# First modulation by quarters of the features, two row tiles of the first weights as whole-row blocks, and a third buffer for the next modulation part

## The chip, the cores and the metric

The kernel runs as one program on all 8 cores of one Trainium2 chip: cores 0 to 3 are one die, cores 4 to 7 the other. The metric is the device time of the slowest core in microseconds (us). The engines of a core are named as in the profile: PE (TensorE, matmul; PEld is its weight load), DVE (VectorE), ACT (ScalarE), POOL (GpSimd) and SP (SyncE, which here only issues DMAs). All transfers of a core run on 16 DMA engines; those that SP issues are queue q1, those of POOL queue q0.

## What is computed

Two sequences go through a trunk of two layers (width 1024). Each core pads its sequence to 512 tokens. Cut to what matters here, the reference does this at the start of the first layer:

```python
mod = silu(c) @ w_mod[0] + b_mod[0]                    # c: 1024, w_mod[0]: 1024 x 6144
sh1, sc1, g1, sh2, sc2, g2 = split(mod, 6)
h = rmsnorm(x, norm1_g[0]) * (1 + sc1) + sh1           # x: T x 1024
z = h @ even_w_in[0]                                   # aq, ak, av, bq, bk, bv, bg, blr
# bq, bk (256 columns each) and blr (32) feed gated linear attention, whose values are bv (512)
# aq, ak, av (512 each) feed differential attention
```

After the mixer come the SwiGLU half of layer 0, and layer 1 with another mixer and its SwiGLU half.

## The kernel before

All matmuls of the trunk are fp32 work made of three passes: a weight tile is split into a high part (ACT copies it to a rounded type, `w_hi`) and a rest (DVE subtracts, `w_lo`), the activations likewise (`hs_hi`, `hs_lo`), and PE multiplies high by high, high by rest and rest by high. Every weight therefore goes from a DMA (`raw`) through ACT, then DVE, to PE. There is no scheduler: each engine runs a list that the code writes out, and semaphores tie the lists together. The order of the lists sets everything.

The start of the program, which the change rewrites:

- SP loads `x_rows`, then for each of the 8 row tiles k of `w_mod[0]` the columns of the first half of the features (`first_mod_columns(0, k)`: 512 columns of the shift and 512 of the scale, 512 KB, tile `wide`), with the small constants between them, then the first four row tiles of the 512 columns of bq and bk (`bqk_halves(0)`, four transfers of 256 KB in runs of 512 B), `low_raw`, then the second half of the columns and of the weights. Behind these stand the loads of `bv0` (the values), the copy of `x` to memory (`x_kept`, semaphore `x_spilled`), three masks, and the loads of `aq0`.
- PE transposes `x`, multiplies silu(c) by the columns (`modulate_first`, L1073: 4 column groups of 32 rows, each an fp32 product), turns the resulting row into columns (`turn_rows`, L1081), and then runs `start_units` (L1234): for each row tile k the products of the 4 units `bqk0` and the unit `lowrank0`, 15 matmuls of 512 columns. It runs k = 0 to 3 with the second half of the columns spread behind k = 0, 1 and 2, turns again, and runs k = 4 to 7.
- Between a turn and the first matmul behind it stand: ACT copies the row out of PSUM (`mod_row`, L1956, ahead of the turn), DVE adds the bias (L2378) and makes the gain (L2362), ACT makes `hs_hi` (L1965), DVE `hs_lo` (L2497) and the rests of the weights (L2291).
- PE goes on with `bv0` (L1132: two units of 4 token tiles, 24 matmuls of 256 columns each), then with `aq0` and `ak0` (L1170). The unit `bv0` writes the PSUM banks 0 to 3; bank 0 is used ahead of it by the third `bqk0` unit, and ACT empties the banks in the order `low` (L1873), `z_b` 0 to 3 (L1851).
- While it runs `bv0` and `aq0`, PE also multiplies the next part of the modulation (3072 columns, 16 pieces `half_raw` of 768 KB, L1102). POOL loads the pieces into 2 buffers (`half_loads`, L961): the first two after `x_spilled`, each later one when the piece two before it has been used.
- Beside this ACT and DVE compute the gates of the linear attention, in four rounds. In ACT's list the rounds (L2009 to L2021) are woven between the takes of `bv0`'s tiles out of PSUM (`z_bv`, L1859), and all of it stands behind the high parts of `aq0`'s weights (L1779). In DVE's list the rounds (L2660 to L2679) stand behind the rests of `aq0`'s weights (L2309).

The buffers of `aq0`'s weights are those of `bqk0`, so SP waits with each of `aq0`'s loads until PE has finished the `bqk0` unit there.

## Time and profile before

| | us |
|---|---|
| median of the runs | 1000.28 |
| lowest run | 998.52 |
| profiled execution, its own time | 1001.67 |
| its span, slowest core (core 6) | 999.9 |
| span of the next slowest core (core 0) | 999.2 |
| span of the fastest core (core 5) | 984.3 |

The profiled execution took 1.77 us more than its span, and 1.39 us more than the median. PE is busy for 922.4 us of the span (92%), DVE for 648.6 us, ACT for 426.6 us; the transfers average 164 GB/s over the span, but 246 GB/s in its first 140 us. All times within the span are counted from its start.

### The profile page before, as it was taken

To read this page: it belongs to the slowest core of one execution; us is meant where nothing else is said; L and a number is where in the kernel's file an instruction comes from. 1 tells how busy PE (TensorE), PEld (TensorE's weight loads), DVE (VectorE), ACT (ScalarE), POOL (GpSimd) and SP (SyncE) were. 2 spreads that over 40 slices of the span, in tenths; PEclk is the share of its full clock that TensorE was granted. 3 is DMA by queue.
4 is the path that set the end of the run, shared out by engine and by line. 5 is a ranking of instruction groups with operands and counts; after the bars stand their busy time and mean duration, and the time that the engine had idled before them with its cause. 6 is when DMAs were issued, how large, how long until landed. Compare 5 with 4: busy or idle time off the path is not lost.

```text
span 999.9 us, 13118 instructions; the slowest of 8 cores (984.3 to 999.9 us)
## 1 busy us (share of the span) xinstructions
PE 922.4 (92%) x4981; PEld 740.1 (74%) x4981; DVE 648.6 (65%) x1103; ACT 426.6 (43%) x729; POOL 103.3 (10%) x138
## 2 busy tenths in 40 slices
PE   4889989998999898999999999999998899879995
PEld 3567657887766687787888888888886788758874
DVE  4446535325787797787768786332679864579976
ACT  4335522224667552231123322222545554567764
POOL 3001010000000001111111111000008500100000
PEclk9889999999999999999999999999999999979999
DMA  9988661104011546777777774332330550699994
GB/s 262 272 252 251 201 214 57 43 9 127 17 38 43 137 121 177 231 218 203 213 212 229 210 230 139 97 90 64 100 127 2 169 190 11 219 302 301 306 298 183
DMA packets 158039, 164.13 MB, mean 164 GB/s; under 512 B 9761, under 2 KB 134882, under 8 KB 157722
## 3 DMA queue, kind: packets, MB, share of 16 engines
q1 hardware_dynamic: 146706, 117.49, 40.1%
q0 software_dynamic: 11264, 45.82, 14.6%
q8 instruction: 40, 0.66, 0.3%
q14 instruction: 21, 0.17, 0.1%
q10 hardware_dynamic: 8, 0.00, 0.0%
HBM read 160.63 MB, written 2.64 MB: 163 GB/s over the span
## 4 chain that ended last, share of the span: by engine, by line
PE 62%; DVE 16%; DMA 10%; ACT 5%; issue 4%; SPq 3%; DVEq 0%; ACTq 0%
PE bank L1170 33%; PE bank L1132 6%; PE bank L1687 4%; DVE w_lo L2309 3%; PE bank L1234 3%; DMA late_raw<-in_w_mod 3%; PE bank L1706 2%; ACT w_hi L1779 2%; DVE late_acc L2346 2%; PE bank L1439 1%; DMA wide<-in_w_mod 1%; PE bank L1459 1%; DMA raw<-in_odd_w_in 1%; PE bank L1307 1%; PE bank L1526 1%
## 5 line engine op out<-in xcount | busy, mean ns | idle before, releaser
L2309 DVE TENSOR_TENSOR w_lo<-raw,w_hi 128x1024 fp32r<-128x1024 f32 (+2 forms) x134 | 157.0, 1189 | 76.6 <-ACT w_hi L1779 76.3
L1779 ACT ACTIVATE w_hi<-raw 128x1024 fp32r<-128x1024 f32 (+2 forms) x136 | 131.1, 987 | 84.7 <-DMA raw<-in_ffn_w_gu 64.3
L1170 PE MATMUL bank<-hs_hi,w_hi 128*128 128x512 f32 x416 | 165.1, 397 | 2.1 <-DVE hs_lo L2526 1.8
L1170 PE MATMUL bank<-hs_lo,w_hi 128*128 128x512 f32 x416 | 162.1, 390 | 0.0
L1170 PE MATMUL bank<-hs_hi,w_lo 128*128 128x512 f32 x416 | 162.0, 389 | 0.0
L1132 PE MATMUL bank<-w_hi,hs_hi 128*128 128x256 f32 x320 | 97.8, 305 | 2.6 <-ACT z_b L1851 2.1
L1170 PEld LDWEIGHTS bank<-hs_hi,w_hi 128*128 128x128 f32 x416 | 78.1, 188 | 25.1 <-issue 5.4
L1132 PE MATMUL bank<-w_lo,hs_hi 128*128 128x256 f32 x320 | 91.7, 287 | 0.0
L1132 PE MATMUL bank<-w_hi,hs_lo 128*128 128x256 f32 x320 | 91.6, 286 | 0.0
L1170 PEld LDWEIGHTS bank<-hs_hi,w_lo 128*128 128x128 f32 x416 | 78.1, 188 | 16.6
L1170 PEld LDWEIGHTS bank<-hs_lo,w_hi 128*128 128x128 f32 x416 | 78.2, 188 | 15.0
L2346 DVE SCALAR_TENSOR_TENSOR late_acc<-late_raw,c_cols,late_acc 128x512 f32<-128x512 f32 x98 | 73.6, 751 | 21.5 <-DMA late_raw<-in_w_mod 18.8
L2328 DVE TENSOR_TENSOR piece_lo<-piece_raw,piece_hi 128x1024 fp32r<-128x1024 f32 x66 | 77.8, 1220 | 7.7 <-ACT piece_hi L1805 7.6
L971 POOL DMA_DIRECT2D late_raw<-in_w_mod x56 | 39.8, 712 | 337.7 <-DVE late_acc L2346 210.6
L1132 PEld LDWEIGHTS bank<-w_hi,hs_hi 128*128 128x128 f32 x320 | 62.3, 195 | 14.7 <-issue 10.6
L1805 ACT ACTIVATE piece_hi<-piece_raw 128x1024 fp32r<-128x1024 f32 x66 | 66.7, 1054 | 11.9 <-DMA piece_raw<-in_ffn_w_gu 8.5
L1170 PE MATMUL bank<-act_hi,w_hi 128*128 128x512 f32 x176 | 69.6, 396 | 1.9 <-DVE act_lo L2641 1.9
L1994 ACT ACTIVATE act_hi<-prod 128x512 fp32r<-128x512 f32 x22 | 13.9, 632 | 133.8 <-DVE prod L2638 128.5
L1170 PE MATMUL bank<-act_lo,w_hi 128*128 128x512 f32 x176 | 69.3, 393 | 0.0
L1170 PE MATMUL bank<-act_hi,w_lo 128*128 128x512 f32 x176 | 69.1, 393 | 0.0
L1132 PEld LDWEIGHTS bank<-w_lo,hs_hi 128*128 128x128 f32 x320 | 62.5, 195 | 0.2
L1132 PEld LDWEIGHTS bank<-w_hi,hs_lo 128*128 128x128 f32 x320 | 62.4, 195 | 0.0
(379 smaller groups left out, 1640.9 us busy)
## 6 DMA issues: line engine op xcount, KB each, us to landing
late_raw<-in_w_mod POOLq DMA_DIRECT2D x56, 512.0 KB, 5.0
raw<-in_ffn_w_gu SPq DMA_DIRECT2D x88, 256.0 KB, 4.1
piece_raw<-in_ffn_w_gu SPq DMA_DIRECT2D x88, 256.0 KB, 9.4
half_raw<-in_w_mod POOLq DMA_DIRECT2D x16, 768.0 KB, 5.6
piece_raw<-in_ffn_w_down SPq DMA_DIRECT2D x22, 512.0 KB, 9.6
wide<-in_w_mod SPq DMA_DIRECT2D x16, 512.0 KB, 11.2
raw<-in_ffn_w_down SPq DMA_DIRECT2D x32, 256.0 KB, 4.2
raw<-in_even_w_in SPq DMA_DIRECT2D x24, 256.0 KB, 8.0
```

The costliest lines, as they stand in the source:

```text
L971: pool.dma_start(late_raw[m % 2][:], src).then_inc(mod_loaded[m % 2], 16)
L1132: last = mm(out, stationary[a], moving[b], start=(k == 0 and n == 0), stop=(k == K - 1 and n == 2))
L1170: last = mm(out_of(u), wk[a], operand(o, k), start=(k == 0 and n == 0), stop=(k == u.ks - 1 and n == 2))
L1234: last = mm(out_of(u)[0:width, :], wk[a], (h_hi, h_lo)[o][:, k, :], start=(k == 0 and n == 0), stop=(k == KD - 1 and n == 2))
L1687: last = mm(bank[own_banks[i]][:], (n_hi, n_lo)[a][:, k, :], weights[:, q], start=(k == 0 and n == 0), stop=(k == KD - 1 and n == 2))
L1706: return mm(bank[4 + m][:], (own_act_hi, own_act_lo)[a][i % 2][:, f, :], weights[:, m * WIDE:(m + 1) * WIDE], start=(i == 0 and f == 0 and ...
L1779: fn(hi, r, ACT.Copy).then_inc(hi_ready, 1)
L1805: fn(piece_hi[j % HI_RING][:], piece_raw[j % RAW_RING][:], ACT.Copy).then_inc(hi_ready, 1)
L1994: fn(act_hi[:, j, :], prod[:], ACT.Copy).then_inc(act_hi_ready, 1)
L2309: v.tensor_tensor(lo, r, hi.bitcast(F32), ALU.subtract).then_inc(lo_ready, 1)
L2328: v.tensor_tensor(piece_lo[j % RAW_RING][:], piece_raw[j % RAW_RING][:], piece_hi[j % HI_RING][:].bitcast(F32), ALU.subtract).then_inc(lo_ ...
L2346: ins = v.scalar_tensor_tensor(acc, late_raw[m % 2][:, kk, :], c, acc, ALU.mult, ALU.add)
```

## The change

The columns of the first modulation come in four quarters of the features instead of two halves: a transfer is 256 columns of the shift and 256 of the scale (256 KB), a product has 128 columns, a turn is one transpose, and `start_units(q)` runs the two row tiles k = 2q and 2q + 1. The weights of `bqk0` come as whole rows: one transfer of 128 rows by 512 columns (2 KB runs) for each row tile, two for each quarter, and ACT and DVE split one row tile at a time. Within a row tile PE goes by passes (all 5 units high by high, then high by rest, then rest by high), except for the last one, which goes by units. The products of quarter q + 1 run in two blocks of four, behind each of the two row tiles of quarter q.

Further: PE's transposes of `x` run without products between them, and all products of the first quarter behind them; the loads of `bv0` wait for the second product of the last quarter, and the second unit's load stands behind `x_kept`; `bqk0` 0 to 3 use the banks 0, 1, 3, 6, and ACT takes `z_b` 0 and 1 ahead of `low`; `half_raw` has three buffers, the third of which waits for `lowrank0`; the first six uses of `half_raw` stand half a token tile later within `bv0`. The core of the diff (left out: renamed semaphores, the plumbing of counters):

```diff
-        half_raw = [at(f"half_raw{b}", Z + (9 + 6 * b) * KB, [P, MOD_HALF]) for b in range(2)]
+        half_raw = [at(f"half_raw{b}", Z + kb * KB, [P, MOD_HALF]) for b, kb in enumerate((9, 15, 40))]
...
-        START_BANKS = {("bqk0", 0): 1, ("bqk0", 1): 3, ("bqk0", 2): 0, ("bqk0", 3): 6, ("lowrank0", 0): 2}
-        START_TAKEN = {("lowrank0", 0): 1, **{("bqk0", n): 2 + n for n in range(4)}}
+        START_BANKS = {("bqk0", 0): 0, ("bqk0", 1): 1, ("bqk0", 2): 3, ("bqk0", 3): 6, ("lowrank0", 0): 2}
+        START_TAKEN = {("bqk0", 0): 1, ("bqk0", 1): 2, ("lowrank0", 0): 3, ("bqk0", 2): 4, ("bqk0", 3): 5}
...
+
+        def start_weights(k):
+
+            return [tensor[:, k, :] for tensor in (bqk_raw, bqk_hi, bqk_lo)]
+
+        def start_loaded(k):
+
+            return raw_loaded[phase["bqk0"][k % 4].first], 16 * (k // 4 + 1)
+        HALVES = QUARTERS
         BEFORE_ODD, ALL_NORMED = 2 * KD, KD
 
...
-            ("bv0", 0, (1, 3, 5, 7)), ("bv0", 1, (1, 3, 5, 7)),
+            ("bv0", 0, (2, 4, 6)), ("bv0", 1, (0, 2, 4, 5, 7)),
...
             def first_mod_columns(a, k):
 
                 if a:
-                    sp.wait_ge(block_loaded[k], 16)
-                src = w["w_mod"][0, k * P:(k + 1) * P, 0:MOD_FIRST].rearrange("p (s h c) -> p s h c", s=2, h=2)[:, :, a, :]
-                sp.dma_start(wide[k][:, a * D:(a + 1) * D].rearrange("p (s c) -> p s c", s=2), src).then_inc(block_loaded[k], 16)
...
+                    sp.wait_ge(block_loaded[k], 16 * a)
+                src = w["w_mod"][0, k * P:(k + 1) * P, 0:MOD_FIRST].rearrange("p (s q c) -> p s q c", s=2, q=QUARTERS)[:, :, a, :]
+                sp.dma_start(wide[k][:, a * MOD_QUARTER:(a + 1) * MOD_QUARTER].rearrange("p (s c) -> p s c", s=2), src
+                             ).then_inc(block_loaded[k], 16)
+
+            def bqk_rows(k):
+
+                loaded, count = start_loaded(k)
+                if count > 16:
+                    sp.wait_ge(loaded, 16)
+                sp.dma_start(bqk_raw[:, k, :], w["even_w_in"][0, k * P:(k + 1) * P, 1536:2048]).then_inc(loaded, 16)
...
-            bqk_halves(0)
+            bqk_rows(0)
             columns("lowrank0", src, 3072, NARROW_E)
-            for k in range(KD):
-                first_mod_columns(1, k)
-            bqk_halves(1)
-            sp.wait_ge(mod_full, HALF_DONE + 2)
-            columns("bv0", src, 2048)
+            bqk_rows(1)
+            for a in range(1, QUARTERS):
+                for k in range(KD):
+                    first_mod_columns(a, k)
+                for k in (2 * a, 2 * a + 1):
+                    bqk_rows(k)
+            sp.wait_ge(mod_full, (QUARTERS - 1) * QUARTER_DONE + 2)
+            columns("bv0", src, 2048, only=phase["bv0"][0])
             sp.wait_ge(tr_free, KD)
             sp.dma_start(x_kept, x[:].rearrange("p k t -> p (k t)")).then_inc(x_spilled, 16)
+            columns("bv0", src, 2048, only=phase["bv0"][1])
             for dst, src_mask in masks:
                 sp.dma_start(dst, src_mask).then_inc(masks_loaded, 16)
             columns("aq0", src, 0)
...
             def half_loads():
                 for m in range(2 * KD):
                     c = MOD_FIRST + m // KD * MOD_HALF
-                    if m >= 2:
-                        pool.wait_ge(half_used, m - 1)
-                    pool.dma_start(half_raw[m % 2][:], w["w_mod"][0, m % KD * P:(m % KD + 1) * P, c:c + MOD_HALF]
-                                   ).then_inc(half_loaded[m % 2], 16)
+                    if m == 2:
+                        pool.wait_ge(group_full, phase["lowrank0"][0].g1)
+                    if m >= 3:
+                        pool.wait_ge(half_used, m - 2)
+                    pool.dma_start(half_raw[m % 3][:], w["w_mod"][0, m % KD * P:(m % KD + 1) * P, c:c + MOD_HALF]
+                                   ).then_inc(half_loaded[m % 3], 16)
...
-            pool.wait_ge(mod_full, HALF_DONE + KD)
+            pool.wait_ge(mod_full, (QUARTERS - 1) * QUARTER_DONE + KD)
             pool.wait_ge(x_spilled, 16)
             half_loads()
...
-                    last = mm(bank[4][32 * c:32 * c + 32, 0:UNIT], c_pad[:, k, :], wide[k][:, a * D + c * UNIT:a * D + (c + 1) * UNIT],
+                    last = mm(bank[4][32 * c:32 * c + 32, 0:P], c_pad[:, k, :],
+                              wide[k][:, a * MOD_QUARTER + c * P:a * MOD_QUARTER + (c + 1) * P],
                               start=(k == 0), stop=(k == KD - 1))
                 pe.wait_ge(row_taken, a + 1)
-                for m in range(2 * a, 2 * a + 2):
-                    last = transpose(bank[5][:, m * P:(m + 1) * P], mod_row[:, m * P:(m + 1) * P], ident[:])
-                last.then_inc(mod_full, 1)
+                transpose(bank[5][:, a * P:(a + 1) * P], mod_row[:, a * P:(a + 1) * P], ident[:]).then_inc(mod_full, 1)
...
-            def start_units(h):
-
+            def start_units(q):
 
                 us = phase["bqk0"] + phase["lowrank0"]
-                for k in range(h * KD // 2, (h + 1) * KD // 2):
-                    pe.wait_ge(h_ready, k + 1)
-                    for u in us:
-                        if k % (KD // 2) == 0 and (h == 0 or u.name == "bqk0"):
-                            weights_split(u, h)
-                        if k == 0 and u.name == "lowrank0":
-                            pe.wait_ge(cols_done, 1)
-                        width = P if u.name == "bqk0" else NARROW_E
-                        wk = [slot_of(wt, u)[:, k * width:(k + 1) * width] for wt in (w_hi, w_lo)]
-                        for n, (a, o) in enumerate(((0, 0), (0, 1), (1, 0))):
-                            last = mm(out_of(u)[0:width, :], wk[a], (h_hi, h_lo)[o][:, k, :],
-                                      start=(k == 0 and n == 0), stop=(k == KD - 1 and n == 2))
-                        if k == KD - 1:
+                passes = (0, 0), (0, 1), (1, 0)
+
+                def product(u, k, n):
+
+                    a, o = passes[n]
+                    if u.name == "bqk0":
+                        out, wk = out_of(u), (bqk_hi, bqk_lo)[a][:, k, u.n * P:(u.n + 1) * P]
+                    else:
+                        out, wk = out_of(u)[0:NARROW_E, :], slot_of((w_hi, w_lo)[a], u)[:, k * NARROW_E:(k + 1) * NARROW_E]
+                    return mm(out, wk, (h_hi, h_lo)[o][:, k, :], start=(k == 0 and n == 0), stop=(k == KD - 1 and n == 2))
+
+                for k in (2 * q, 2 * q + 1):
+                    pe.wait_ge(hi_ready, start_split(k))
+                    pe.wait_ge(h_hi_ready, k + 1)
+                    if k < KD - 1:
+                        for n in range(3):
+                            if n == 1:
+                                pe.wait_ge(h_ready, k + 1)
+                            if n == 2:
+                                pe.wait_ge(lo_ready, start_split(k))
+                            for u in us:
+                                if k == 0 and u.name == "lowrank0" and n != 1:
+                                    pe.wait_ge(cols_done, 1)
+                                    pe.wait_ge((hi_ready, None, lo_ready)[n], LOW_SPLIT)
+                                product(u, k, n)
+                    else:
+                        pe.wait_ge(h_ready, k + 1)
+                        pe.wait_ge(lo_ready, start_split(k))
+                        for u in us:
+                            for n in range(3):
+                                last = product(u, k, n)
                             last.then_inc(group_full, 1)
-                    for j in ((0, 1), (2, 3, 4), (5, 6, 7), ())[k] if h == 0 else ():
-                        modulate_first(1, j)
+                    if q + 1 < QUARTERS:
+                        for j in range(k % 2 * KD // 2, (k % 2 + 1) * KD // 2):
+                            modulate_first(q + 1, j)
...
-                if f == 3:
-                    modulate_first(0, 0)
+                if f == 4:
                     norm_rows(0)
-                if f == 5:
-                    modulate_first(0, 1)
-            for k in range(2, KD):
+            pe.wait_ge(lam_made, 4)
+            for k in range(KD):
                 modulate_first(0, k)
...
-            start_units(0)
-            turn_rows(1)
-            start_units(1)
+            pe.wait_ge(tr_free, KD)
+            for q in range(QUARTERS):
+                turn_rows(q)
+                start_units(q)
...
             def first_norm():
 
-                us = phase["bqk0"]
                 for f in range(KD):
-                    if f % (KD // 2) == 0:
-                        a = f // (KD // 2)
-                        act.wait_ge(mod_full, a * HALF_DONE + KD)
-                        fn(mod_row[:, a * UNIT:(a + 1) * UNIT], bank[4][:, 0:UNIT], ACT.Copy).then_inc(row_taken, 1)
-                        for u in us if a else us[:1]:
-                            split_half(u, a)
-                        act.wait_ge(mod_ready, a + 1)
-                    if f == 1:
-                        for u in us[1:]:
-                            split_half(u, 0)
-                        split_low()
+                    q = f // 2
+                    if f % 2 == 0:
+                        act.wait_ge(mod_full, q * QUARTER_DONE + KD)
+                        fn(mod_row[:, q * P:(q + 1) * P], bank[4][:, 0:P], ACT.Copy).then_inc(row_taken, 1)
+                        act.wait_ge(mod_ready, q + 1)
                     act.wait_ge(scaled_ready, f + 1)
                     last = fn(h_hi[:, f, :], scaled_x[:, f, :], ACT.Identity,
                               scale=gain[0][0][:, f, 0:1], bias=mod[0][:, SH1 + f, 0:1])
                     last.then_inc(h_hi_ready, 1)
+                    if f % 2 == 0:
+                        split_start(f)
+                        if f == 0:
+                            split_low()
+                        split_start(f + 1)
...
-            take_low(phase["lowrank0"][0])
             act.wait_ge(x_spilled, 16)
             mix = mix_even()
             for u in phase["bqk0"]:
+                if u.n == 2:
+                    take_low(phase["lowrank0"][0])
                 take_features(lambda n: z_b[:, n, :], lambda n: B_K ** -0.5 if n < 2 else 1.0)(u)
...
                 for f in range(KD):
-                    if f % (KD // 2) == 0:
-                        first_mods(f // (KD // 2))
-                        dve.wait_ge(mod_ready, f // (KD // 2) + 1)
-                        if f:
-                            dve.wait_ge(h_ready, f - 1)
-                        shifted(f)
-                    if f == 1:
-                        split_low()
-                    if (f + 1) % (KD // 2):
+                    if f % 2 == 0:
+                        first_mods(f // 2)
+                        dve.wait_ge(mod_ready, f // 2 + 1)
                         if f:
                             dve.wait_ge(h_ready, f)
+                        shifted(f)
                         shifted(f + 1)
                     dve.wait_ge(h_hi_ready, f + 1)
                     dve.wait_ge(first_shift, f + 1)
                     v.tensor_tensor(h_lo[:, f, :], normed[f % 2][:], h_hi[:, f, :].bitcast(F32), ALU.subtract).then_inc(h_ready, 1)
-                    if f % (KD // 2) == 0:
-                        for u in phase["bqk0"]:
-                            split_half(u, f // (KD // 2))
-                    if f == KD // 2 - 1:
+                    split_start(f)
+                    if f == 0:
+                        split_low()
+                    if f == 1:
+                        first_scale(6, KD)
+                    if f == 3:
                         make_bands()
```

Two places show what moves. PE, around the second turn; L1073 and L1091 are the products of the modulation columns, L1081 and L1099 the turn, L1234 and L1249 the products of the first units, and brackets name the semaphores waited for. Before, around the only turn in the middle:

```order
L1234 MATMUL bank<-hs_hi,low_hi 32x512
L1234 MATMUL bank<-hs_lo,low_hi 32x512
L1234 MATMUL bank<-hs_hi,low_lo 32x512
L1081 MATMUL bank<-ident,mod_row 128x128 [waits row_taken]
L1081 MATMUL bank<-ident,mod_row 128x128
L1234 MATMUL bank<-hs_hi,w_hi_56 128x512 [waits lo_ready,h_ready]
```

And now, at the first of its three turns in the middle:

```order
L1091 MATMUL bank<-wide_161,c_pad 32x128 [waits block_loaded6]
L1091 MATMUL bank<-wide_161,c_pad 32x128 x3
L1091 MATMUL bank<-wide_162,c_pad 32x128 [waits block_loaded7]
L1091 MATMUL bank<-wide_162,c_pad 32x128 x3
L1099 MATMUL bank<-ident,mod_row 128x128 [waits row_taken]
L1249 MATMUL bank<-hs_hi,bqk_hi 128x512 [waits h_hi_ready,hi_ready]
```

Before, 15 matmuls stand between the last column product and the turn; now the turn comes right behind the last column product, and the matmul behind it waits for the high parts alone.

SP, from the last weights of the first units to the first loads of `aq0`. Before:

```order
L878 DMA raw_52<-in_even_w_in 128x4x128 [waits raw_loaded3]
L807 DMA raw_52<-in_even_w_in 128x4x256 [waits mod_full]
L807 DMA raw_52<-in_even_w_in 128x4x256 x3
L894 DMA x_kept<-x 128x4096 [waits tr_free]
L896 DMA key_mask<-in_masked 128x512
L896 DMA own_mask<-in_own 128x4
L896 DMA valid_cols<-in_valid_columns 128x4
L807 DMA raw_52<-in_even_w_in 128x4x128 [waits group_full]
```

Now:

```order
L890 DMA bqk_raw<-in_even_w_in 128x512 [waits raw_loaded3]
L822 DMA raw_52<-in_even_w_in 128x4x256 [waits mod_full]
L822 DMA raw_52<-in_even_w_in 128x4x256
L909 DMA x_kept<-x 128x4096 [waits tr_free]
L822 DMA raw_52<-in_even_w_in 128x4x256 x2
L912 DMA key_mask<-in_masked 128x512
L912 DMA own_mask<-in_own 128x4
L912 DMA valid_cols<-in_valid_columns 128x4
L822 DMA raw_52<-in_even_w_in 128x4x128 [waits group_full]
```

Half of `bv0`'s load has moved behind `x_kept`, and the `mod_full` that the first half waits for is now reached in the third quarter of the first units instead of behind their first row tile.

## Rows read from the trace of the kernel before

**Rows 1.** Span and granted clock of the slowest core.
```profile
core 6: 999.9 us, clock 0.980
```

**Rows 2.** Chain of waits of core 6 in order of time: start us, us, what.
```profile
12.58 13.55 DMA wide<-in_w_mod
...
30.62 5.46 PE bank L1234 x15
...
40.76 1.43 PE bank L1073 x24
...
47.26 3.67 PE bank L1234 x15
...
54.01 14.20 PE bank L1234 x54
...
75.52 5.84 DMA raw<-in_even_w_in
...
108.78 3.01 PE bank L1170 x12
```

**Rows 3.** PE's waits, core 6, 60 to 160 us: us, times, longest.
```profile
PE bank L1102 <- DMA half_raw<-in_w_mod: 3.6, 2, 2.8
PE bank L1132 <- ACT z_b L1851: 2.1, 1, 2.1
PE bank L1170 <- ACT z_bv L1859: 0.3, 1, 0.3
```

**Rows 4.** PE's waits, core 3, the same stretch.
```profile
PE bank L1338 <- ACT kd_tok L2000: 4.1, 1, 4.1
```

**Rows 5.** Timeline of core 6 around the turn in the middle.
```profile
47.33 0.38 ACT L1956 ACTIVATE mod_row<-bank 128x256 f32<-128x256 f32 x1 [14.26 <-PE bank L1073]
47.61 2.45 ACT L1759 ACTIVATE w_hi<-raw 128x512 fp32r<-128x512 f32 x4
...
50.76 0.38 PE L1081 MATMUL bank<-ident,mod_row 128*128 128x128 f32 x2
51.25 0.17 DVE L2378 TENSOR_TENSOR mod<-bank,b_cols 128x8 f32<-128x8 f32 x1 [12.32 <-PE bank L1081]
51.45 0.16 DVE L2362 SCALAR_TENSOR_TENSOR gain<-mod,v_cols 128x4 f32<-128x4 f32 x1
51.65 0.81 ACT L1965 ACTIVATE hs_hi<-scaled_x,mod,gain 128x512 fp32r<-128x512 f32 x1 [1.59 <-DVE gain L2362]
```

**Rows 6.** PE's timeline, core 6: last transposes, a small product, first matmul of bv0.
```profile
19.73 1.09 PE L1332 MATMUL bank<-ident,x_rows 128*128 128x128 f32 x8
...
22.19 0.38 PE L1608 MATMUL bank<-lam_s,ones 1*128 1x1 f32 x2
...
71.67 0.38 PE L1132 MATMUL bank<-w_hi,hs_hi 128*128 128x256 f32 x1 [2.11 <-ACT z_b L1851]
```

**Rows 7.** Stretches of core 6: busy us by engine, PEclk, DMA share, GB/s.
```profile
60.00:64.00 4.00, 4.00 (x19) 3.06 (x18) 0.78 (x1) 0.00 (x0) 0.00 (x0) 1.00 0.79 246
64.00:68.00 4.00, 4.00 (x19) 3.04 (x18) 0.00 (x0) 0.00 (x0) 1.10 (x2) 1.00 0.21 40
...
72.00:76.00 4.00, 4.00 (x23) 4.00 (x22) 2.36 (x2) 2.29 (x4) 0.00 (x0) 0.57 1.05 305
...
132.00:136.00 4.00, 1.58 (x11) 0.83 (x12) 0.83 (x1) 2.21 (x3) 0.40 (x1) 1.00 0.74 303
```

**Rows 8.** POOL's and SP's timeline, core 6: issue of half_raw, of aq0's weights.
```profile
64.57 1.10 POOL L961 DMA_DIRECT2D half_raw<-in_w_mod  x2 [55.35 <-DMA x_kept<-x]
...
66.84 3.54 SPq L807 DMA_DIRECT2D raw<-in_even_w_in  x4
```

**Rows 9.** SP's DMA queue, core 6, 68 to 72 us: packets, MB, share of the engines.
```profile
q1 hardware_dynamic: 12, 0.01, 1.0%
```

**Rows 10.** ACT's timeline: last of aq0's high parts, core 6 and core 3.
```profile
81.39 1.06 ACT L1779 ACTIVATE w_hi<-raw 128x1024 fp32r<-128x1024 f32 x1 [1.19 <-DMA raw<-in_even_w_in]
...
83.20 1.06 ACT L1779 ACTIVATE w_hi<-raw 128x1024 fp32r<-128x1024 f32 x1 [0.62 <-DMA raw<-in_even_w_in]
```

More of the change, by code:

```diff
@@ L467, in build @@
             if u.name == "bqk0":
-                u.piece0, u.rest = u.n, [("dve", u.n + 1), ("dve", 4 + 1 + u.n + 1)]
                 continue
             if u.name == "lowrank0":
-                u.piece0, u.rest = 4, [("dve", 4 + 1)]
-                unit_pieces = rests["dve"] = 2 * 4 + 1
+                unit_pieces = rests["dve"] = KD + 1
                 continue
@@ L644, in build @@
         row_taken = sem("row_taken")
-        half_loaded = [sem(f"half_loaded{b}") for b in range(2)]
+        half_loaded = [sem(f"half_loaded{b}") for b in range(3)]
         half_used = sem("half_used")
@@ L1752, in _, with split_start @@
             splits = [phase["bv0"][0].i, 0]
-            def split_half(u, h):
-                act.wait_ge(raw_loaded[u.first], 16 * (h + 1))
-                r, hi, _ = unit_parts(u, 0)
-                q = slice(h * SLOT // 2, (h + 1) * SLOT // 2)
-                fn(hi[:, q], r[:, q], ACT.Copy).then_inc(hi_ready, 1)
+            def split_start(k):
+                act.wait_ge(*start_loaded(k))
+                r, hi, _ = start_weights(k)
+                fn(hi, r, ACT.Copy).then_inc(hi_ready, 1)
             def split_low():
@@ L2162, in _ @@
             table("exp_ln")
[L2163 to L2164 removed]
+            act.wait_ge(lam_made, 2)
+            fn(lam_s[0:1, 0:2], lam_s[0:1, 0:2], ACT.Exp).then_inc(lam_made, 1)
             table("sqrt")
@@ L2373, in first_mods @@
             def first_mods(a):
-                dve.wait_ge(mod_full, (a + 1) * HALF_DONE)
-                place = lambda columns: columns.rearrange("p (s h c m) -> p s h c m", s=2, h=2, c=2)[:, :, a, :, :]
+                dve.wait_ge(mod_full, (a + 1) * QUARTER_DONE)
+                place = lambda columns: columns.rearrange("p (s q c) -> p s q c", s=2, q=QUARTERS)[:, :, a, :]
                 last = v.tensor_tensor(place(mod[0][:, 0:2 * KD, 0]),
-                                       bank[5][:, a * UNIT:(a + 1) * UNIT].rearrange("p (m s c r) -> p s c m r", m=2, s=2, c=2)[:, :, :, :, 0],
+                                       bank[5][:, a * P:(a + 1) * P].rearrange("p (s c r) -> p s c r", s=2, c=2)[:, :, :, 0],
                                        place(b_cols[:, 0:2 * KD]), ALU.add)
-                gains(last, 0, KD + a * KD // 2, KD + (a + 1) * KD // 2)
+                gains(last, 0, KD + 2 * a, KD + 2 * a + 2)
             def half_steps(u, slot):
@@ L2458, in first_root, with first_scale @@
                     v.tensor_scalar(rstd_diag[:, t, :], ident[:], mean_sq[:, t:t + 1], None, ALU.mult).then_inc(rdiag_ready, 1)
-            def first_scale():
+            def first_scale(f0, f1):
                 dve.wait_ge(rstd_full, TILES)
-                for f in range(KD):
+                for f in range(f0, f1):
                     dve.wait_ge(tr_free, f + 1)
```

71 lines of the change are left out of this document (31 added, 40 removed).

## The prediction

> **What bounds the kernel now.** I read the spans by core first: core 6 is the slowest with 999.9 us [rows 1], and core 0 has 999.2 by the table above, so what is worked out on core 6 must not make another core the slowest. Then the chain of waits, in the first 140 us alone, since every instruction that moves stands there. It begins with a transfer: the columns of the first half land at 26.13 (12.58 + 13.55). From 30.62 it is PE in the first units, with one hole of about 3 us before 54.01; PE ends them at 69.56, 2.11 before `bv0`'s first matmul at 71.67 [rows 6]. Before that end the chain has left PE for a stretch that is not PE's: the weights of `aq0`, asked for as the units finish, land at 81.36 (75.52 + 5.84), and from there the chain goes through ACT and DVE to PE's first matmul of `aq0` at 108.78 [rows 2]. PE's own waits seem to contradict this: between 60 and 160 us it waits 2.1 us for the take of `z_b`, 3.6 us for `half_raw`, and only 0.3 us for ACT's take of `z_bv` [rows 3]. Both are right: PE's path and the path through `aq0`'s weights, ACT and DVE arrive within 0.3 us of each other. Core 3 shows what that means. Its last high part of `aq0` starts 1.8 us later than core 6's (83.20 against 81.39) [rows 10], and its PE waits 4.1 us for an ACT operation of the gates [rows 4]. So from the landing of `aq0` to PE's `aq0` there is a chain of 27.4 us (108.78 less 81.36) without slack, and later landing is passed on in full. Behind 140 us PE is the bound almost everywhere, and nothing is changed there: a shift at 140 us is the shift at the end.
>
> **First quarter.** Ahead of its last column lie 2.1 MB less. At 305 GB/s [rows 7] that is 6.9 us: it lands at 19.2. But after the change all 8 products stand behind the transposes of `x`, whose last block ends at 20.8, and behind three small products, of which the first takes 0.38 [rows 6], together some 0.7. Without products between them the transposes end about 1 us earlier, so the columns' products begin at about 20.5. Three row tiles of 256 columns take 1.43 us [rows 2], 0.48 each, and half of that for 128 columns: 8 x 0.24 = 1.9, to 22.4. Then the turn: row copy 0.3 (0.38 for twice the columns), transpose 0.25, bias 0.17, gain 0.16, `hs_hi` 0.81, high part of one row tile 0.61 (2.45 / 4) [rows 5], and six handovers of some 0.04: 2.5 us. `hs_lo` and the rests of the weights no longer stand in it, since the first five matmuls need high parts alone. First matmul: 24.9, against 30.62.
>
> **The first units.** 8 row tiles at 3.67 [rows 2] are 29.4 us. Six blocks of four products at 0.95 are 5.7, against 8 x 0.48 = 3.8 before. Three turns in the middle, which nothing covers, at 2.5 are 7.5; before there is one. The clock: the granted share is 0.57 at 72 to 76 us, the half level for most of the stretch, behind PE's wait of 2.11 us; but at 132 to 136 it stays 1.00 although PE was busy for only 1.58 of 4 us [rows 7]. So a hole of 2.5 us sometimes drops the clock to the lower level and sometimes not. A drop costs 1.8 (the first row tile took 5.46, a later one 3.67) [rows 2]. There are four holes; I take two drops, 3.6, with 0 and 7.2 as ends. The same sum for the kernel before (29.4 + 3.8 + a hole of 3.1 + two drops) gives 39.9 for the 38.9 measured (69.56 less 30.62), so I take 1 off. End of the first units: 24.9 + 29.4 + 5.7 + 7.5 + 3.6 - 1.0 = 70.1, against 69.56 before. The 5.7 us gained at the start are spent on two more turns and the extra blocks.
>
> **Behind them.** The new banks and the order by units in the last row tile remove the wait of 2.1 us [rows 3]: the first `bqk0` unit is done 12 matmuls, 2.8 us, before the last, and ACT takes it meanwhile (its earlier place ahead of `low` makes that 0.8 us). With the hole the slow stretch at 72 us goes. Counting that, PE begins `bv0` at 71.7 + 1.6 = 73.3 before (the slow stretch taken as 1.6 there) and at 70.2 after: 3.1 us sooner.
>
> **The transfers.** This is where I expect the gain to be lost. SP's wait for `mod_full` ahead of `bv0` ends, after the change, when PE has made two products of the last quarter: 24.9 + 2 x (7.34 + 1.9) + 2 x 2.5 + 3.67 + 0.5, with one drop of 1.8 and 0.6 of the correction: 53.7. By then all columns and weights have long landed (12.3 MB at about 300 GB/s: 45 us), so the queue stands empty for some 9 us that were full before. After 53.7: about 2 us to the first byte (an estimate: at 64 to 68 us the queue moved 40 GB/s after an issue at 64.57 [rows 7, 8], which is 3 us; I take 2), half of `bv0`, 1.05 MB at 300 GB/s, 3.5 us, and `x_kept`, 2.1 MB at 246 GB/s [rows 7], 8.5 us: `x_spilled` at 67.7, say 68, against 64.57 before. ACT's take of the first `z_b` waits for it too; PE would notice only if it came later than the end of the units less 0.8 us. POOL starts its pieces then, and SP may issue `aq0` at 67.4 (70.1 less 2.8), hardly later than before, 66.84 [rows 8]. But before only two pieces of `half_raw` and `aq0` follow (1.57 + 2.10 MB), and the engines are busy for 0.21 of the time just ahead [rows 7]. After the change, from 68 on, come the second half of `bv0` and the masks (1.31 MB), two pieces (1.57), `aq0` (2.10) and the third piece, which waits only for `lowrank0` (0.79): 5.77 MB at 300 GB/s, 19.2 us. `aq0` lands at 87.2, 5.8 us later, and PE's `aq0` begins at 114.6. PE's 3.1 us go into waiting.
>
> **Third buffer.** Each later piece is asked for one use earlier. The wait of 2.8 us for a piece [rows 3], the hole at 132 to 136 us [rows 7], lies behind 108.78, so it counts: -2.8 if it goes (PE being late, pieces have more time), 0 if transfers keep it. I take -2.8. The uses half a tile later change no sum: a piece lands by about 77 for the first use at 70.2 + 5.8.
>
> **Sum.** +5.8 - 2.8 = +3.0 us. The profiled execution's 1001.67 becomes 1004.7; it stood 1.39 above the median, so the median of 1000.28 becomes **1003**. Core 0 goes through the same steps; I take core 6 to stay the slowest. This case's own range: with 0 or 4 drops `x_spilled` moves by -1.8 or +1.8; if the third piece comes behind `aq0`, -2.6; if the wait for a piece stays, +2.8: 999 to 1008.
>
> **Rivals.**
> - `aq0` lands on time: the queue, being empty at 54 us, is quicker, and the third piece and the second half of `bv0` don't stand in the way. Then the chain holds PE at 108.78 as before and 2.8 us go; if the gates have more slack than core 3 suggests, PE's 3.1 us come on top. 997.5 and 994; I put 996. For it: `x_spilled` and `aq0` are issued at most 3 us later than now. Against it: the bytes.
> - Slower: the queues take turns. Then POOL's pieces and SP's loads share from 68 on, and SP's 3.41 MB get half of 300 GB/s for as long as pieces are asked for (3.15 MB with the one that follows the first use): 22.7 us, `aq0` at 90.7, +9.3 - 2.8 = +6.5: 1007. It decides the sign as soon as `aq0` lands later than 84.2 (81.4 + 2.8). Against it: with pieces issued at 64.57 and `aq0` at 66.84, the engines gave q1 1.0% of their time between 68 and 72 us [rows 9] while the pieces had the rest: who comes first is served first.
>
>   The Trainium skill, "DMA: Bandwidth & Descriptors", section "Queues, rings and completion order", states the rule of this rival: an engine goes round the queues that have work, a packet from each. The row speaks against it here, so I give it little.
> - The quarter doesn't come early: SP's issues with the constants between them, or PE's products in one row, keep the first matmul at 28 or later. All above then moves by 3 us or more: 1006.5.
>
> **How the numbers follow.** Forecast 0.55, aq0 on time 0.2, taking turns 0.13, no early quarter 0.12. The range takes in the forecast's own range and most of the rivals: 995.5 to 1008.5. A change of 2% (20 us), about what a measurement of this kernel can tell from none, lies outside every case: 0.97 for the same, 0.01 faster and 0.02 slower for what I don't see.
>
> **What would show it.** In the profile of the changed kernel: first matmul of the first units near 25; three holes of about 2.5 us before turns, some followed by a granted clock near a half; no wait for `z_b`; DMA share low between 46 and 54; `half_raw` first issued near 68; `aq0`'s last high part at 87 or later, and PE waiting for ACT or DVE in `bv0` by some 8 us; no wait for `half_raw`. I am wrong if the first units end before 66 or after 74, or if `aq0` lands by 82.

## The result and the profile after

Run in turn with the kernel before, the changed kernel took 1021.01 us (median of 1019.55, 1021.01 and 1025.50), and the kernel before 998.52 and 1000.28: ratio 1.021, 95% interval 1.017 to 1.025. Executions that ran some per cent longer at a lower granted clock are left out of these times and of every ratio below; with them the medians are 1023.25 and 1009.61. My 1003.0 was 18 us short, and the range (to 1008.5) did not hold the result. The profiled execution took 1021.01 us.

The slowest core after is core 7. On it and on core 6 the records show a granted clock of 0.81 in long stretches between 30 and 185 us, which the other six cores do not have, so I read core 4 on both sides: a span of 996.2 us before and 1014.1 after. Core by core, in us:

| | before | after |
|---|---|---|
| spans, smallest to largest | 984.3 to 999.9 | 1004.5 to 1018.7 |
| first matmul of the first units, mean of 8 cores | 30.3 | 24.4 |
| first matmul of `bv0`, mean | 71.3 | 72.9 |
| first matmul of `aq0`, mean (range) | 108.5 (106.6 to 112.6) | 125.3 (122.7 to 131.0) |

From PE's first matmul of `aq0` to the end of the span it is 876 to 892 us in both kernels: what the change costs, it costs ahead of `aq0`. The last line is therefore the measure of most experiments below. The chain of waits of core 4 after the change (start us, us, what) answers to [rows 2]:

```profile
25.13 3.74 PE bank L1249 x15
28.87 1.01 PE bank L1091 x32
29.88 3.64 PE bank L1249 x15
...
37.07 5.31 PE bank L1249 x15
...
50.66 5.31 PE bank L1249 x15
...
57.58 13.47 DMA x_kept<-x
71.63 14.55 DMA half_raw<-in_w_mod
86.23 1.51 PE bank L1119 x8
...
90.57 9.23 DMA raw<-in_even_w_in
99.83 1.06 ACT w_hi L1809
...
127.20 3.01 PE bank L1187 x12
```

The chain starts as forecast (25.13), and then passes through three transfers: `x_kept`, the first piece of `half_raw`, the last part of `aq0`. PE's waits of core 4 between 20 and 170 us (us, times, longest), which answer to [rows 3]:

```profile
PE bank L1119 <- DMA half_raw<-in_w_mod: 7.8, 1, 7.8
PE bank L1249 <- ACT bqk_hi L1789: 7.4, 4, 1.9
PE bank L1373 <- DVE gt L2686: 6.8, 1, 6.8
```

The wait for `z_b` is gone here, as it should be (0.8 us of it are left on core 2). In its place PE stands 7.8 us for a piece in the middle of `bv0`, and 6.8 us for the gates: DVE makes them behind the low parts of `aq0`, so that is `aq0`'s landing at second hand. How much falls to which differs by core: cores 0 and 5 wait 0.3 us for a piece, and 14.5 and 13.6 us for the gates. Why the transfers are late is in the windows of core 4 (stretch, length, engines, granted clock, DMA share, GB/s), which answer to [rows 7]:

```profile
44.00:48.00 4.00, 4.00 (x46) 2.73 (x44) 0.00 (x0) 0.00 (x0) 0.00 (x0) 1.00 1.01 351
48.00:52.00 4.00, 1.72 (x10) 1.22 (x7) 2.66 (x7) 2.84 (x5) 0.00 (x0) 0.96 0.12 44
52.00:56.00 4.00, 4.00 (x15) 2.61 (x18) 1.16 (x2) 0.00 (x0) 0.00 (x0) 0.61 0.00 0
56.00:60.00 4.00, 4.00 (x46) 3.10 (x45) 0.00 (x0) 0.00 (x0) 0.00 (x0) 1.00 0.40 79
...
76.00:80.00 4.00, 2.43 (x14) 1.50 (x12) 0.00 (x0) 0.00 (x0) 0.00 (x0) 1.00 0.42 114
80.00:84.00 4.00, 0.00 (x0) 0.00 (x0) 2.36 (x2) 2.00 (x2) 0.00 (x0) 0.80 1.05 304
```

From 48 to 58 us the DMA engines do almost nothing; SP stands at `mod_full`. The issues of SP and POOL on core 4 (start us, us, queue, what) answer to [rows 8]:

```profile
56.60 0.93 SPq L822 DMA_DIRECT2D raw<-in_even_w_in  x2
57.58 0.50 SPq L909 DMA_DIRECT2D x_kept<-x  x1
58.12 2.04 SPq L822 DMA_DIRECT2D raw<-in_even_w_in  x2
60.20 5.97 SPq L912 DMA_DIRECT2D key_mask<-in_masked  x1
...
70.18 29.72 SPq L822 DMA_DIRECT2D raw<-in_even_w_in  x12
```
```profile
71.63 1.10 POOL L979 DMA_DIRECT2D half_raw<-in_w_mod  x2 [62.41 <-DMA x_kept<-x]
73.18 0.53 POOL L979 DMA_DIRECT2D half_raw<-in_w_mod  x1 [0.45 <-PE bank L1249]
88.06 0.53 POOL L979 DMA_DIRECT2D half_raw<-in_w_mod  x1 [14.36 <-PE bank L1119]
92.61 0.53 POOL L979 DMA_DIRECT2D half_raw<-in_w_mod  x1 [4.01 <-PE bank L1119]
96.45 0.53 POOL L979 DMA_DIRECT2D half_raw<-in_w_mod  x1 [3.32 <-PE bank L1119]
```

From 70 us on the pieces and `aq0` are asked for together: three pieces, all by 74 us, stand in POOL's queue beside `aq0` in SP's. How the two share the engines is in the queues' rows (packets, MB, share of the engines' time; q0 is POOL's, q1 SP's), here of core 4 at 84 to 88 and then at 96 to 100 us:

```profile
q0 software_dynamic: 188, 1.02, 86.2%
q1 hardware_dynamic: 253, 0.13, 11.4%
...
q0 software_dynamic: 219, 1.25, 88.6%
q1 hardware_dynamic: 190, 0.09, 7.8%
```

The pieces get seven eighths of the engines' time. Their packets hold 5.4 KB on the mean (1.02 MB / 188), `aq0`'s 0.5 KB (0.13 / 253), and about as many of each pass. The Trainium skill, "DMA: Bandwidth & Descriptors", section "Queues, rings and completion order", says that an engine goes round its queues packet by packet; in this stretch the trace agrees with it.

### The profile page after: what moved, and what is told of

It is laid out like the page before. It is cut to its first block, busy times and chain, and to the rows that moved or that the text cites. A ratio compares the mean times of both kernels' runs of the same rounds, so it can differ in the third digit from the quotient of the medians.

```text
span 1018.7 us, 13407 instructions; the slowest of 8 cores (1004.5 to 1018.7 us)
## 1 busy us (share of the span) xinstructions
PE 938.3 (92%) x5109; PEld 753.4 (74%) x5109; DVE 648.8 (64%) x1107; ACT 428.4 (42%) x731; POOL 103.3 (10%) x138
## 4 chain that ended last, share of the span: by engine, by line
PE 64%; DVE 14%; DMA 9%; ACT 5%; SPq 4%; issue 4%; DVEq 0%; ACTq 0%; POOLq 0%
PE bank L1187 33%; PE bank L1149 9%; DVE w_lo L2338 3%; PE bank L1718 3%; SPq L869 3%; PE bank L1249 2%; DMA late_raw<-in_w_mod 2%; DVE late_acc L2375 2%; ACT w_hi L1809 2%; PE bank L1119 1%; DMA x_kept<-x 1%; PE bank L1474 1%; PE bank L1494 1%; PE bank L1561 1%; PE bank L1737 1%
## 5 line engine op out<-in xcount | busy, mean ns | idle before, releaser
L1809 ACT ACTIVATE w_hi<-raw 128x1024 fp32r<-128x1024 f32 (+2 forms) x136 | 131.2, 987 | 91.0 <-DMA raw<-in_ffn_w_gu 62.4
L1187 PE MATMUL bank<-hs_hi,w_hi 128*128 128x512 f32 x416 | 168.0, 404 | 1.4 <-DVE hs_lo L2552 1.4
L1187 PE MATMUL bank<-hs_lo,w_hi 128*128 128x512 f32 x416 | 165.0, 397 | 0.0
L1187 PE MATMUL bank<-hs_hi,w_lo 128*128 128x512 f32 x416 | 164.8, 396 | 0.0
L1187 PEld LDWEIGHTS bank<-hs_hi,w_lo 128*128 128x128 f32 x416 | 80.1, 193 | 16.8
```

What stands on the lines that cost most here:

```text
L1187: last = mm(out_of(u), wk[a], operand(o, k), start=(k == 0 and n == 0), stop=(k == u.ks - 1 and n == 2))
L1809: fn(hi, r, ACT.Copy).then_inc(hi_ready, 1)
```

## The experiments

Theory A: `x_kept`, standing behind the later wait for `mod_full`, comes late and takes pieces, masks and `aq0` with it. Theory B: the third buffer lets pieces crowd out `aq0`. Theory C came later: the open turns at the start, that is, the three times that PE stands while a row is turned (in the expectation for masks_early alone, C names the hole in the traffic at 76 to 80 us). All ratios are to the kernel before on the same chip; "`aq0`" is the mean over eight cores of PE's first matmul of `aq0`.

| run | ratio, 95% interval | `aq0`, us |
|---|---|---|
| kernel before | 1 | 108.5 |
| the change | 1.0208, 1.0168 to 1.0248 | 125.3 |
| x_early | 1.0098, 1.0080 to 1.0117 | 117.3 |
| two_buffers | 1.0160, 1.0119 to 1.0200 | 120.5 |
| masks_early | 1.0179, 1.0155 to 1.0202 | 123.1 |
| x_masks_two | 1.0008, 0.9978 to 1.0038 | 109.2 |
| x_masks_gate | 1.0056, 1.0020 to 1.0092 | 110.1 |
| before_three | 1.0062, 1.0036 to 1.0087 | 112.5 |
| before_late_x | 1.0097, 1.0076 to 1.0119 | 115.0 |
| gate | 1.0225, 1.0188 to 1.0261 | 120.9 |
| cover | 1.0152, 1.0095 to 1.0209 | 117.2 |
| cover_early | 1.0078, 1.0046 to 1.0110 | 113.5 |
| cover_two | 1.0034, 0.9998 to 1.0070 | 107.8 |

### x_early: the copy ahead of the wait

```diff
+            sp.wait_ge(tr_free, KD)
+            sp.dma_start(x_kept, ...).then_inc(x_spilled, 16)
             sp.wait_ge(mod_full, (QUARTERS - 1) * QUARTER_DONE + 2)
             columns("bv0", src, 2048, only=phase["bv0"][0])
-            sp.wait_ge(tr_free, KD)
-            sp.dma_start(x_kept, ...).then_inc(x_spilled, 16)
```

> The changed kernel with the copy of x to x_kept issued right behind the last quarter's weights, ahead of the wait for mod_full instead of behind bv0's first unit; nothing else. Theory A (the late copy): in the changed kernel the queue stands empty from about 48 to 57 us, x_kept lands at 71 to 73, and the pieces of half_raw, the masks and aq0 all come in one burst behind it. With the copy in the empty stretch x_kept lands at about 57, the first two pieces are there by 70, PE's wait for half_raw in bv0 (7.8 us on core 4) goes, aq0 lands at 78 to 84 instead of 96 to 104, PE's wait for the gates (6.8 us on core 4) shrinks to below 2, and the time is 0.993 to 1.000 of the kernel before. Theory B (the third buffer): three pieces outstanding, and a new one with each use, crowd aq0 out wherever they start; then aq0 still lands at 90 or later, the gates' wait stays above 4 us, and the ratio is 1.008 or more.

The wait for `half_raw` in `bv0` is gone on the cores read (2, 4, 7), and half of the loss with it, as only A had it. But the ratio, 1.0098, is B's number (1.008 or more), and the last high part of `aq0`'s weights starts on ACT at 86.5 to 92.7 us, behind A's 78 to 84. PE's waits of core 2, and POOL's issues there:

```profile
PE bank L1373 <- DVE gt L2686: 7.3, 1, 7.3
```
```profile
71.95 0.53 POOL L979 DMA_DIRECT2D half_raw<-in_w_mod  x1 [10.14 <-PE bank L1249]
78.32 0.53 POOL L979 DMA_DIRECT2D half_raw<-in_w_mod  x1 [5.84 <-PE bank L1119]
82.17 0.53 POOL L979 DMA_DIRECT2D half_raw<-in_w_mod  x1 [3.32 <-PE bank L1119]
```

The wait for the gates remains (3.1 us on core 4, 4.6 on core 7): the third piece, and one with every use, still runs beside `aq0`. A is a cause and not the only one.

### two_buffers: the third buffer taken back

```diff
-                    if m == 2:
-                        pool.wait_ge(group_full, phase["lowrank0"][0].g1)
-                    if m >= 3:
-                        pool.wait_ge(half_used, m - 2)
-                    pool.dma_start(half_raw[m % 3][:], ...
+                    if m >= 2:
+                        pool.wait_ge(half_used, m - 1)
+                    pool.dma_start(half_raw[m % 2][:], ...
```

> The changed kernel with two buffers for half_raw, each later piece asked for two uses behind, as in the kernel before; the places of the uses and all else as changed. Theory A (the late copy): x_kept still lands at 71 to 73 and the first piece at 83 or later, so PE's wait for it in bv0 stays at 6 us or more; aq0 comes forward by the third piece only, 2 to 5 us, and PE loses part of that again waiting for pieces; ratio to the kernel before 1.013 to 1.020. Theory B (the third buffer): aq0 lands at 88 or earlier and the ratio is below 1.008.

Core 2's waits:

```profile
PE bank L1117 <- DMA half_raw<-in_w_mod: 7.8, 2, 6.2
...
PE bank L1371 <- DVE gt L2684: 2.1, 1, 2.1
```

It is the reverse of x_early: `aq0` comes forward, the wait for the first piece stays. A's number was met, and the 4.8 us that `aq0`'s start gains lie in the 2 to 5 us that A allowed for the third piece. In the time they are not clear of noise: 1.0160 and the change's 1.0208 have intervals that overlap.

### masks_early: the masks ahead of the wait

The three loads of masks stand ahead of the wait for `mod_full`, and nothing else moves.

> The changed kernel with the three loads of masks issued ahead of the wait for mod_full; x_kept and all else as changed. The traffic between 74 and 78 us on core 4 was 126 and 13 GB/s while the two small masks came last, and ACT waited 5.6 us for them. If that hole and not the late copy holds up the pieces (theory C), the first piece lands 3 to 5 us earlier, aq0 as well, and the ratio to the kernel before falls to 1.016 or less; by theory A (the late copy) the first piece is held by x_kept and by POOL's start behind it, the gain is the 0.26 MB of the masks, about 1 us, and the ratio is 1.018 to 1.021.

1.0179 is A's number (from 1.018) within its interval, and above C's (to 1.016). On core 4 the hole is gone (DMA share 1.00 from 76 to 80 us, against 0.42), yet `aq0` starts only 2.2 us sooner on the mean: the hole is a part, but a small one.

### before_three: the third buffer alone

The edit of two_buffers the other way round, in the kernel before; to free a semaphore for it, three of another step are made one.

> The kernel before with the third buffer for half_raw alone (the third piece waits for lowrank0, each later one for the use three before it; three semaphores of the lambda are one, to have a number free), the uses in their old places. By theory A (the late copy) the third buffer costs little: the third piece is asked for at about 70, behind the first half of aq0's issues, aq0 lands 0 to 3 us later than the 81.4 of the kernel before, the wait of 2.8 us for a piece goes, and the ratio is 0.997 to 1.003. By theory B (the third buffer) aq0 lands at 88 or later and the ratio is 1.006 or more.

1.0062 is B's number (1.006 or more), and A's is missed. B's landing of `aq0`, 88 or later, holds on core 4 alone: the last high part starts at 95.9 there and at 79.8 to 86.7 on the others. The cores differ: on cores 0, 3 and 6 PE starts `aq0` at 107.2 to 107.4, as before, and on core 4 at 123.3, where it waits for the gates:

```profile
PE bank L1338 <- DVE gt L2660: 12.9, 1, 12.9
```

### before_late_x: the late copy alone

```diff
-            sp.wait_ge(tr_free, KD)
+            sp.wait_ge(h_ready, KD)
             sp.dma_start(x_kept, ...)
```

> The kernel before with one wait moved: SP issues x_kept only when DVE has made the last low part of the first units (at about 58.5 us instead of 48.8); masks and aq0 stand behind it as before, two buffers. It is the late copy without any of the change. By theory A x_kept lands at about 69 to 71 instead of 64, the first piece some 5 to 7 us later, aq0's last high part starts at 86 to 92, and the ratio is 1.004 to 1.012. If the copy's place does not matter by itself (theory B alone), aq0 stays at 81 to 87 and the ratio is 0.998 to 1.003.

1.0097, in A's range: the late copy by itself, with none of the change, costs half of what the change costs. POOL's first pieces of core 6 go out at 69.01 instead of the 64.57 of [rows 8]:

```profile
69.01 1.10 POOL L961 DMA_DIRECT2D half_raw<-in_w_mod  x2 [59.79 <-DMA x_kept<-x]
```

### x_masks_two: both causes undone

x_early, masks_early and two_buffers together.

> The changed kernel with x_kept and the three masks ahead of the wait for mod_full, and with two buffers for half_raw again. So far the early copy alone gave 1.0098 and the two buffers alone 1.016, where the change as a whole gave 1.0208. If the late copy and the third buffer are two causes that add up (theory A+B), both together give 0.996 to 1.004: aq0's last high part starts below 85 us on most cores (81 to 87 in the kernel before, 94 to 99 after the change), no wait of PE for the gates above 2 us, and PE begins aq0 at 106 to 111. If a third cause is left in the new start of the kernel (theory C: three turns and the lower clock behind them), aq0's weights come as early, but PE is late by itself and the ratio stays at 1.006 or more.

1.0008: the loss is gone, and so is the third cause that I had kept open. All else of the change is still in this run, the quarters, the whole rows of weights, the banks and the places of the uses, and neither costs nor gains beyond the interval. Core 4's waits, and SP's issues of `aq0` with what follows (20.45 us for the same 12 issues that took 29.72):

```profile
PE bank L1117 <- DMA half_raw<-in_w_mod: 0.8, 2, 0.5
```
```profile
68.04 20.45 SPq L822 DMA_DIRECT2D raw<-in_even_w_in  x12
```

### x_masks_gate and gate: three buffers, the third piece behind aq0

```diff
                     if m == 2:
                         pool.wait_ge(group_full, phase["lowrank0"][0].g1)
+                        pool.wait_ge(raw_loaded[phase["aq0"][-1].first], phase["aq0"][-1].loaded)
```

> As x_masks_two, but with the three buffers of the change: the third piece is asked for only when the last of aq0's weights has landed. If what the third buffer costs is that pieces take transfer time from aq0 (theory B), the order of the transfers is all that matters: aq0 is alone from about 73 us and its last high part starts at 78 to 83, PE waits 1 to 4 us for the third piece but no longer for the gates, begins aq0 at 104 to 109, and the ratio is 0.992 to 1.001, not slower than with two buffers. If the third buffer costs by something else, its place in memory or the order of waits on POOL, the ratio is 1.004 or more.

`aq0` starts at 110.1, near the two buffers' 109.2, and that speaks for the order of transfers. The ratio does not settle it: 1.0056 is above what I expected of the order alone (to 1.001) and in the range that I gave to another cause (1.004 or more), while its interval overlaps that of x_masks_two. On core 4 PE waits 3.3 us for the third piece, and cores 0 and 1 of the profiled execution ran at a mean clock of 0.95. How much of the rest is the gate's, the clock's or the third buffer's place in memory stays open.

> The changed kernel with its late x_kept, and only the wait of the third piece for aq0's last weights added. By theory B aq0 then has two pieces ahead of it and none beside it: its last high part starts at 86 to 91 instead of 94 to 99, but PE's wait of 6 to 8 us for the first piece stays, as the late copy causes it (theory A), and a wait for the third piece comes on top; ratio 1.010 to 1.017. If the late copy is all (theory A alone), aq0 moves by the 0.79 MB of one piece at most, 3 us, and the ratio is 1.017 or more.

With the late copy kept, the ratio, 1.0225, is A's number (1.017 or more) and not B's (1.010 to 1.017); its interval overlaps that of the change, so the time was not better. `aq0` itself moved as B had it: its last high part starts at 90.7 us on the mean, 7.0 sooner than after the change, where A alone allowed 3, and PE starts `aq0` at 120.9 (125.3 without the gate). In the profiled execution cores 6 and 7, at a mean clock of 0.945, were the slowest with 1028.7 and 1035.0 us; cores 0 to 5 took 992.9 to 1011.4 us, against 1004.5 to 1014.1 after the change. Why the ratio shows nothing of that stays open. The trace also shows that now the pieces come late, and PE of core 4 waits for them twice:

```profile
PE bank L1120 <- DMA half_raw<-in_w_mod: 6.6, 2, 4.5
```

### cover, cover_two, cover_early: the turns laid under products

```diff
                             if n == 1:
+                                if k % 2 == 1:
+                                    turn_rows(q + 1)
                                 pe.wait_ge(h_ready, k + 1)
...
-                    if q + 1 < QUARTERS:
-                        for j in range(k % 2 * KD // 2, (k % 2 + 1) * KD // 2):
+                    if q + 1 < QUARTERS and k % 2 == 0:
+                        for j in range(KD):
                             modulate_first(q + 1, j)
...
+            turn_rows(0)
             for q in range(QUARTERS):
-                turn_rows(q)
                 start_units(q)
```

cover_two and cover_early add this to x_masks_two, cover_early with the three buffers.

> The changed kernel with its three turns in the middle laid under PE's products: all 8 column products of the next quarter come behind the first row tile of a pair, and the turn behind the first pass (5 matmuls) of the second; transfers, buffers and places of the uses as changed. It prices the new start. After the change PE stood 2.5 us at each of the three turns and had the half clock level behind each (5.31 us for a row tile that takes 3.64 otherwise), 12.5 us in all. If these are PE's to win (theory C), the first units end at 60 to 64 us instead of 71 to 73; SP's wait for mod_full then ends at about 49 instead of 56.6, so that x_kept is no longer late (theory A), and the ratio to the kernel before is 0.990 to 1.000 although the third buffer stays. If the columns' landing takes PE's time instead (a quarter with its weights, 2.6 MB, needs 8.7 us at 300 GB/s, as long as two row tiles and the products), PE waits for wide, the first units end at 66 or later, and the ratio stays above 1.002.

> The covered turns with the other two causes undone as well: x_kept and the masks ahead of the wait for mod_full, two buffers for half_raw (this was 1.0008 with open turns). By theories A, B and C together aq0's last high part starts at 66 to 74 us (76 to 82 with open turns), PE begins aq0 at 95 to 102 instead of 107 to 111, and the ratio is 0.986 to 0.994. If the transfers bound all of it, the first units end sooner but PE waits longer for half_raw or for the gates, it begins aq0 at 104 or later, and the ratio is 0.997 to 1.002.

> As cover_two with the three buffers of the change. By theory B the third piece stands beside aq0's weights, which come 3 to 10 us later than with two buffers: ratio 0.004 to 0.010 above that of cover_two. If the third buffer hurts only when x_kept is late, the ratio is the same as with two buffers within 0.003.

PE does end the first units early, at 62.4 on core 2 of cover_two (71.0 less the wait below). But `bv0`'s weights then land at 68.47. The waits of core 2, a row of its chain, and the queues' rows from 64 to 68 us:

```profile
PE bank L1147 <- ACT z_b L1881: 8.6, 1, 8.6
```
```profile
50.98 17.49 DMA raw<-in_even_w_in
```
```profile
q0 software_dynamic: 187, 1.07, 80.4%
q1 hardware_dynamic: 269, 0.26, 21.3%
```

ACT splits `bv0`'s weights ahead of its take of `z_b`, so PE waits for the transfers, and there too the pieces get most of the engines' time while SP's weights pass 0.26 MB. cover_two gives 1.0034, about what x_masks_two gave: with this order of loads the 9 us won on PE are worth nothing. An order with `bv0`'s weights ahead of the pieces was not run. As a loss of PE's own time theory C falls. By another way the open turns do cost: in cover SP's wait ends sooner, `x_kept` lands at 61.3 to 67.2 us instead of 67.8 to 72.6, and `aq0` starts 8.1 us sooner on the mean. The ratio, 1.0152, is still far above 1, with the three pieces beside `aq0`; its interval overlaps that of the change. cover_early lies 0.0044 above cover_two, the price that B expected, and its `aq0` starts 5.7 us later; the intervals of the two ratios overlap. No version here beats the kernel before.

## Why the prediction was wrong, step by step

- **First quarter**: right. 24.9 forecast, 25.13 on core 4.
- **First units**: end at 72.7 on core 4, not 70.1. The row tile behind each of the three turns in the middle ran at the lower clock level for a part (granted 0.76, 0.61 and 0.67 in the windows 36 to 40, 52 to 56 and 64 to 68): 5.31 for the two in the chain above, against 3.64. That is three drops and not two; blocks took 1.01 to 1.05, not 0.95; and the 1.0 that I took off was not there. cover_two shows that with an early copy this costs nothing; in the change it made SP's wait for `mod_full`, and so the copy, later.
- **The wait for `z_b`**: gone but for 0.8 us on core 2, right. What it freed was spent: `bv0` begins at 72.7 on core 4, 72.0 before.
- **Transfers, `x_spilled`**: the mechanism was right, the size small. The wait ended at 56.6, not 53.7; `x_kept` landed at 71.05, not 68.
- **Transfers, `aq0`**: this is the step that failed. I let everything behind 68 go by bytes, 5.77 MB in 19.2 us, to 87.2; it was 99.8 on core 4, 12.6 later. `x_kept` gives 3.0. The stretch 76 to 80 moved 0.46 MB where 1.2 would have passed at 300 GB/s: 2.5. And I counted three pieces, 2.36 MB, where by the queues' rows of the windows from 76 to 100 us POOL moved 4.54 MB: 2.2 MB more, 7.3 us. Each piece used had asked for the next one, and pieces went ahead of `aq0`, not behind. Of the three terms the last carries the failure: on cores 0 and 5 `x_kept` landed at 68.1 and 67.8, as forecast, and the engines were busy all through 76 to 80, but six pieces, 4.72 MB, passed from 68 to 97 us, and the last high part of `aq0` starts at 97.7 and 96.2.
- **Third buffer, -2.8**: wrong in sign. Put into the kernel before it costs 0.6% (before_three, clear of noise); taken back in the changed kernel it gives 0.5% (two_buffers, not clear of noise), and from x_early to x_masks_two, with the masks, 0.9% go. The wait for a piece did not go either; it moved to `bv0` and became 7.8, since the first piece (by 77 in the prediction) landed at 86.2.
- **The 27.4 us from `aq0` to PE**: right. Core 4: 99.80 to 127.20, and 27.3 to 28.2 on the eight cores, counted from the start of the last high part.
- **The rival of queues taking turns** was the nearest, and I put it at 0.13. Its price was wrong as well: by "half of 300 GB/s" I split the bytes evenly, where the packets pass evenly and a piece's are ten times as large. The row against it [rows 9] told nothing of sharing: in it `aq0`'s queue had its first packet only behind 71 us. From 71.5 to 72.5 us of the same core, when both queues moved, they passed about as many packets each:

```profile
q0 software_dynamic: 52, 0.30, 86.4%
q1 hardware_dynamic: 44, 0.02, 9.6%
```

The late copy is the larger cause and the third buffer the smaller: undone one by one they give back 8.0 and 4.8 us of `aq0`'s start, together (with the masks) 16.1 of 16.8; added one by one to the kernel before they cost 6.5 and 4.0. The masks alone give 2.2, so the three undone one by one make 15.0 of the 16.1. That the two added to the kernel before make only 10.5 of the 16.8 I put down to their meeting, as pieces that start late run beside `aq0`, and with three of them more so; no run has just these two together there.

## What to carry to other kernels

When a wait at the head of a queue becomes later, look at every load behind it, and move those that do not need the wait ahead of it. A deeper buffer on one queue is paid by the loads of the other: count not the pieces outstanding at the start but all that the uses release until the critical load has landed, and, as the rows here have it where both queues have work, split the engines' time by packets, not by bytes. And a time gained on PE is worth only what the transfers of the same stretch leave of it.

## What was not expected of the hardware

- With pieces of 6 KB rows and weights of 512-byte rows queued at once, the weights got 0.13 MB in 4 us (11.4% of the engines' time) against 1.02 MB. Just ahead SP was held in its issues, for which no run shows the reason; the row of its loads on core 4 (duration ns, smallest, median, largest) has one of 9.4 us, at 77.3 us:

```profile
L822 SPq DMA_DIRECT2D raw<-in_even_w_in x20: 368/658/9372, 56.6 to 127.6; - x20
```

- On core 4 POOL's first pieces, asked for at 71.63, had moved 0.07 MB by 80 us, while the engines were busy for 0.42 of the last 4 us; before, on core 6, pieces asked for at 64.57 moved 1.23 MB from 68 to 72 us. On the other cores the engines were busy for 0.90 or more of 76 to 80 us, but there too the first piece took 8.6 us or more from issue to landing (before: 4.7 to 6.4). Part of it was ahead in SP's queue (half of `bv0`, the masks); why core 4's engines stood idle in between stays open.
